# Dealing the next quad's projections out in 128-row halves

**Trace summary.** The page is one execution under the profiler, slowest core; times in us unless marked ns, Lnnn a source line. Parts: engine busy times, 40 slices in busy tenths (PEclk is TensorE's granted clock), DMA queues, the critical chain, the costliest instruction groups (busy, mean ns, idle before and its releaser), DMA issues. The chain is left out here.

```text
span 3016.9 us, 32787 instructions
## 1 busy us (share of the span) xinstructions
PE 2668.4 (88%) x13261; PEld 2220.1 (74%) x13261; DVE 1525.6 (51%) x2249; ACT 1175.6 (39%) x1477; POOL 378.2 (13%) x464
## 2 busy tenths in 40 slices
PE   7997899999999999997789999978899665489898
PEld 6876778878776787886668878767788544388797
DVE  4555454454443545544445554555555535735445
ACT  4533444344442444442444443434344323033343
POOL 0002300000011000000210000023492012500000
PEclk9998999999987999998889999979999777689899
DMA  7543345545431454552235545533356210034453
GB/s 216 184 157 112 98 135 186 185 159 187 141 107 53 162 190 159 182 187 86 89 98 182 187 158 186 171 95 115 98 184 193 70 42 28 1 126 160 135 192 135
DMA packets 314968, 417.05 MB, mean 138 GB/s; under 512 B 18761, under 2 KB 273090, under 8 KB 314818
## 3 DMA queue, kind: packets, MB, share of 16 engines
q1 hardware_dynamic: 314818, 414.96, 42.7%
HBM read 413.87 MB, written 1.05 MB: 138 GB/s over the span
## 5 line engine op out<-in xcount | busy, mean ns | idle before, releaser
L378 DVE TENSOR_TENSOR wlo<-raw,whi 128x2048 fp32r<-128x2048 f32 (+3 forms) x402 | 913.6, 2278 | 717.0 <-ACT whi L370 716.8
L370 ACT ACTIVATE whi<-raw 128x2048 fp32r<-128x2048 f32 (+3 forms) x402 | 748.0, 1868 | 498.2 <-DMA raw<-in_ffn_w_dram 441.2
L476 PE MATMUL ps<-whi,xh 128*128 128x512 f32 (+4 forms) x2056 | 801.3, 390 | 94.8 <-DVE xl L1105 64.2
L477 PE MATMUL ps<-wlo,xh 128*128 128x512 f32 (+4 forms) x2056 | 790.3, 384 | 0.0
L478 PE MATMUL ps<-whi,xl 128*128 128x512 f32 (+4 forms) x2056 | 789.0, 384 | 0.0
L476 PEld LDWEIGHTS ps<-whi,xh 128*128 128x128 f32 x2056 | 407.4, 198 | 176.6 <-DVE xl L1105 70.3
L478 PEld LDWEIGHTS ps<-whi,xl 128*128 128x128 f32 x2056 | 406.2, 198 | 71.6
L477 PEld LDWEIGHTS ps<-wlo,xh 128*128 128x128 f32 x2056 | 407.7, 198 | 69.0
L476 PE MATMUL ps<-whi,oh 128*128 128x512 f32 x960 | 384.1, 400 | 3.6 <-DVE ol L1480 2.8
L478 PE MATMUL ps<-whi,ol 128*128 128x512 f32 x960 | 375.3, 391 | 0.0
L477 PE MATMUL ps<-wlo,oh 128*128 128x512 f32 x960 | 375.0, 391 | 0.0
(11 more groups left out here) (281 smaller groups left out, 2558.1 us busy)
## 6 DMA issues: line engine op xcount, KB each, us to landing
raw<-in_ffn_w_dram SPq DMA_DIRECT2D x352, 512.0 KB, 4.7
raw<-in_ffn_w_dram SPq DMA_DIRECT2D x88, 1024.0 KB, 4.9
raw<-in_w_ff_dram SPq DMA_DIRECT2D x32, 1024.0 KB, 5.3
raw<-in_w_out_dram SPq DMA_DIRECT2D x20, 1024.0 KB, 5.0
raw<-in_w_in_dram SPq DMA_DIRECT2D x20, 1024.0 KB, 5.1
raw<-in_dsa_w_in_dram SPq DMA_DIRECT2D x32, 512.0 KB, 4.7
raw<-in_dsa_w_in_dram SPq DMA_DIRECT2D x12, 1024.0 KB, 5.2
raw<-in_fox_w_in_dram SPq DMA_DIRECT2D x16, 512.0 KB, 4.4
```

What stands on the lines that cost most here:

```text
L370: act.activation(hi(u)[:, 0:w], raw[:, (slot[u] + 1) % SLOTS, 0:w], ACT.Copy).then_inc(sem("hi_ready"), 1)
L378: dve.tensor_tensor(lo(u)[:, 0:w], raw[:, (slot[u] + 1) % SLOTS, 0:w], hi(u)[:, 0:w].bitcast(F32), ALU.subtract).then_inc(sem("lo_ready"), 1)
L476: pe.matmul(o, ah, bh, start=start, stop=False, skip_group_check=True)
L477: pe.matmul(o, ah, bl, start=False, stop=False, skip_group_check=True)
```

**Old kernel.**

- time, median of 3 runs: 3008.84 us (3004.07 to 3015.06)
- the profiled execution: 3018.69 us, its span 3016.9 us
- TensorE (PE) busy: 2668.4 us, 88%
- VectorE (DVE) busy: 1525.6 us, 51%
- ScalarE (ACT) busy: 1175.6 us, 39%
- GpSimd (POOL) busy: 378.2 us, 13%
- granted TensorE clock, mean: 0.921
- TensorE waits for GpSimd's p, all stages: 70.1 us, 33 times

**Computes.**

```python
def causal_block_attention(q, k, v, scale, cum=None):
    for i in range(S // Q_BLOCK):                    # 2 blocks of 128 queries
        lo, hi = i * Q_BLOCK, (i + 1) * Q_BLOCK
        s = jnp.einsum('bqhd,bkhd->bhqk', q[:, lo:hi], k[:, :hi]) * scale
        ...
        p = jax.nn.softmax(jnp.where(mask, s, -jnp.inf), axis=-1)
        outs.append(jnp.einsum('bhqk,bkhd->bqhd', p, v[:, :hi]))

def fox_mixer(x, w_in, b_f, w_out):
    q, k, v, f = jnp.split(x @ w_in, [d, 2 * d, 3 * d], axis=-1)   # 16 heads of 64
    ...
    return o.reshape(B, S, d) @ w_out
```

**Patch.**

`proj` is split into its waits (`ahead_of`) and two halves (`part`), and the halves are placed apart in `quad`. The signal follows the second half.

```diff
                     def proj(q, j):
+                        ahead_of(q, j)
+                        part(q, j, 0)
+                        part(q, j, 1)
+
+                    def ahead_of(q, j):
 
                         v = unit_of(st, q, j)
                         unit_ready(pe, v)
...
-                        for t in range(NT):
-                            ...
-                        used(last)
+
+                    def part(q, j, t):
+
+                        v = unit_of(st, q, j)
+                        if mla and j == 0:
+                            last = token_major(pe, ps[:, t, 0:384], v, 0, 384, t, range(3), 384)
+                        elif mla:
+                            last = token_major(pe, ps[:, 2, t * 256:(t + 1) * 256], v, 0, 256, t, range(2), 256, k0=3)
+                        elif j == 2:
+                            last = token_major(pe, ps[:, 2, t * 256:(t + 1) * 256], v, 0, 256, t, range(KT), 256)
+                        else:
+                            last = wide(q, j, t)
+                        if t:
+                            used(last)
...
                         turn(q, 0)
                         if nxt:
-                            proj(q + 1, 0)
+                            ahead_of(q + 1, 0)
+                            part(q + 1, 0, 0)
                         scores(q, 0)
                         scores(q, 1)
                         turn(q, 1)
                         if nxt:
-                            proj(q + 1, 1)
+                            part(q + 1, 0, 1)
+                            ahead_of(q + 1, 1)
+                            part(q + 1, 1, 0)
                         pturn(q, 0)
                         pturn(q, 1)
                         scores(q, 2)
                         scores(q, 3)
+                        if nxt:
+                            part(q + 1, 1, 1)
                         values(q, 0)
                         values(q, 1)
                         if nxt:
-                            proj(q + 1, 2)
+                            ahead_of(q + 1, 2)
+                            part(q + 1, 2, 0)
                         pturn(q, 2)
                         pturn(q, 3)
+                        if nxt:
+                            part(q + 1, 2, 1)
                         values(q, 2)
                         values(q, 3)
```

**Forecast.** The prediction took TensorE to bound the twelve quads, with only holes counting. Dsa 11, fox 9, mla 9 and a lower clock 5 sum to 34 us, so 3008.8 becomes 3043 us, range 3023 to 3062.

**Outcome.** Slower: a run takes 1.4% more time than it did.

The changed kernel takes 3051.27 us (median of 4 runs, 3051.03 to 3056.20). The kernel before, with one more run beside it, has a median of 3011.95 us (4 runs). The ratio of the means is 1.0138, with a 95% interval of 1.0114 to 1.0163: slower by about 42 us. (The medians alone differ by 39 us. Against the eleven runs of the kernel before that stand beside the first experiments, median 3008.58 us, the difference is 43.)

A forecast was written before the change was run, and what follows sets the result against it.

The forecast's parts named there:

- TensorE is the limit in these quads: First three quads of each of four attention stages, twelve quads: TensorE almost packed, matmul work unchanged, so only holes count.
- The main cause: ScalarE copies the next quad's q and k when unit 1 is finished: Dsa and fox: ScalarE's in-order stream delays pT and exponentials, as unit 1 ends behind the transposes and scores.
- the hole before the value products grows from 1.03 to 2.7 us: Dsa quads: hole 1.7 us longer, 0.5 more before later transposes, 0.3 back; 1.9 x 6 = 11 us.
- Fox has more cover before: Fox stage: longer scores gave more cover before, so it loses about 3 x 3 = 9 us.
- Mla keeps the start of its first p chain: Mla stage: p chain start kept, but copies of units 1 and 2 precede pT and exponentials; 3 us a quad, 9 in all.
- A lower clock costs 5 us: TensorE: longer holes may lower the clock, as six transposes took 1.80 us against 0.82 after one hole; 5 us allowed.
- The terms for holes: The losses forecast for the attention stages without the clock allowance: dsa 11, fox 9 and mla 9 us.
- The sum: Whole program: 11 + 9 + 9 + 5 = 34 us lost, so 3008.8 becomes 3043 us.
- The other side: slack absorbs the late copies: Twelve quads: slack absorbs ScalarE's late copies, only covered holes count, 12 x 0.5 us back, about 3003 us; faster 0.05.

The follow-up runs named there:

- the first experiments: Four follow-ups run together: changed kernel with unit 1 whole 3016.09 us, pT copy first 3052.59, this quad first on three engines 2979.78; kernel before with those orders 2990.31.

**Why the prediction came out as it did.**

The forecast was 3043 us, in a range of 3023 to 3062, slower with a chance of 0.90; the measurement is 3051.27 us, about 42 us slower than before. The main cause is a queue on ScalarE. TensorE finishes unit 1, the second of the next quad's three weight units, about 4 us later; ScalarE waits for it to copy the next quad's q and k, and behind that copy, in its fixed order, stand this quad's copy of pT (the transposed p) and the exponentials of heads 2 and 3, for which TensorE then waits. With the second half of unit 1 alone put back, the kernel took 3016.09 us. The steps of the forecast, one by one:

- *TensorE is the limit in these quads, the amount of work is unchanged, and only holes count.* The direction holds: PE busy fills 73.0 of 77.1 us of the first dsa stretch before. But idle time is only 27 of the 45 us by which the four stretches grew; 18 us are the same matmuls taking longer (mean granted clock 0.87 to 0.84 in fox, 0.85 to 0.76 in mla).
- *The main cause: ScalarE copies the next quad's q and k when unit 1 is finished, and behind that in its fixed order stand the copy of pT and the exponentials; unit 1 now finishes behind the transposes and scores that used to cover this.* Shown. With only the second half of unit 1 put back ahead of the transposes, the ratio to the kernel before was 1.0025 instead of 1.0138, and the hole before the value products of a dsa quad fell from 2.55 to 1.03 us. With the halves left in place and this quad's work put ahead of the next quad's on the three other engines, the kernel took 2979.78 us. The same three orders took the kernel before to 2990.31 us: they gain some 18 us there and 71 in the changed kernel. Moving the pT copy alone left the changed kernel at 3052.59 us, as the exponentials behind the copies then made TensorE wait 2.91 us a little later.
- *In a dsa quad the hole before the value products grows from 1.03 to 2.7 us, with 0.5 us more before the next transposes and 0.3 us back at the last pT, 1.9 us a quad.* Measured in the second quad: holes of 2.55 and 0.38 us, the last 0.32 us gone, and 1.93 us in all (25.25 to 27.18). The other quads of the two dsa stages lost between 1.9 and 3.2 us. Together the six have 9 us more idle time where 11 were expected, and 5 us of longer matmuls.
- *Fox has more cover before and loses 3 us a quad, 9 us.* It has three holes of 2.55 us that were not there before, and 7 us more idle time in all. The stage lost 14 us, the other 7 in longer matmuls.
- *Mla keeps the start of its first p chain and loses 3 us a quad from the late copies of units 1 and 2.* The start was kept: ScalarE's first copy used to wait for the second turn and now waits for the second half of unit 0 just behind it, and the same TensorE work stands ahead of both. The wait for p still grew from 3.19 to 3.85 us, as only half of unit 1 is now left to fill it. The late copies are there: in the second quad the waits behind them are 0.57, 1.91 and 1.47 us. This stage lost 17.3 us instead of 9, of which 11 are idle time and 6 are longer matmuls.
- *A lower clock costs 5 us.* This is the term that was mis-sized. The terms for holes came to 29 us and measured 27; PE busy rose by 18.2 us for the same matmuls, against the 5 us allowed. The 5 us were an allowance from one slow stretch behind one hole. The 18.2 us are an upper bound for the clock, since busy time also grew where the clock did not fall: by 0.36 us in the second dsa quad, at a granted clock of 1.00 before and after. They are not a cost of halving as such: with the new orders of the other engines the halved kernel had 296.5 us of PE busy in the four stretches, less than the 304.9 before. Why the clock was lower stays open. In an mla quad slow matmuls follow waits of 3.85 and 1.47 us (six transposes in 1.80 us instead of 0.82, value products in 0.69 instead of 0.43), but not one of 1.91 us. In fox they come without a wait. And with the holes of dsa and fox filled by other matmuls the kernel still took 3052.07 us.
- *The sum.* The four stretches grew by 45 us in the traces where 34 were forecast, and the whole program by about 42. The terms for holes were right in sum partly by luck: dsa and fox were each 2 us too high and mla 2 us too low.
- *The other side: slack absorbs the late copies.* It did not. ScalarE is idle 7.29 us ahead of the copies, but that is idle time spent waiting in line, and it delays everything behind. The other road to a gain, covering the last pT with the second half of unit 2, is real but small: with the other engines' orders mended, the halved kernel took 2979.78 us and the unhalved 2990.31 us.

The Trainium skill states in "PSUM — Partial Sum Buffer", section "Engine vs sequencer instructions", that the queues of ScalarE, VectorE and GpSimd are strict first in, first out. The trace agrees: in the changed kernel ScalarE copied pT at 328.56 us, though the transposes it needs had ended by 321.9.

**What to carry to other kernels.**

When a producer's last piece is moved later, look not at its own consumer but at everything that stands behind that consumer's wait in the fixed orders of the other engines; here the q and k copies were in no hurry, and what starved was the softmax behind them. Breaking work into smaller fillers paid here only once nothing urgent stood behind the signals at its end: the same halves cost 42 us with the old orders and gained about 10 us once each engine did the current quad's work first. Moving a single item, the pT copy, out of the line moved the hole to the next item in it (3052.59 us). Moving the whole chain on all three engines mended it (2979.78 us); whether ScalarE's order alone would have been enough was not tested.

**What the runs showed of the hardware.**

TensorE's granted clock fell in fox without a hole in front of it. In the changed kernel's second fox quad it had no wait recorded since 869.46 us. It ran the transposes of p at 890.46 us and the scores of heads 2 and 3, half of which are products over 16 rows, at the short times (0.69 us for a pair of these); then the next ones took 1.22 us, and the projection behind them was slow as well:

```profile
894.11 1.06 PE L1764 MATMUL ps<-qkT 64*128 64x256 f32 x2
895.10 1.22 PE L1767 MATMUL ps<-cum,ident 16*128 16x256 f32 x2
896.25 0.80 PE L476 MATMUL ps<-whi,xh 128*128 128x512 f32 x1
```

The granted clock over stretches of the changed kernel: mla turn and projections, mla wait, mla transposes and scores behind the wait, and the fox stretch above (length, PE busy, clock, DMA share, GB/s):

```profile
1487.83:1491.00 3.17, 3.17 (x24) 1.00 0.00 0
1491.10:1494.90 3.80, 0.04 (x1) 1.00 0.23 71
1494.99:1498.60 3.61, 3.51 (x13) 0.53 0.00 0
894.11:901.40 7.29, 7.29 (x17) 0.53 0.00 0
```

0.53 is nearly the lower level, 1.2 of 2.4 GHz. In mla it fell after a wait of 3.85 us, in fox after 3.6 us of transposes and scores with no wait recorded. The halved kernel with the new orders of the other engines shows it for a whole stage. No wait is recorded in its fox stretch, whose busy time equals its length, yet its granted clock is 0.90:

```profile
824.85:924.62 99.77, 99.77 (x517) 76.08 (x517) 41.53 (x111) 35.13 (x76) 11.52 (x24) 0.90 0.29 95
```

Two of its quads took 31.75 and 31.66 us and the middle one 36.36 us, with the same work. So in this kernel idle time alone does not tell where the clock will fall. Nor does one hole tell it. With only ScalarE's pT copy moved ahead, two dsa quads had the same wait of 2.91 us at the same place. In the one shown with that experiment six transposes then took 1.80 us, the granted clock over the quad was 0.88, and it took 29.44 us. In the other, the third of the second dsa stage, the transposes kept their short time, the clock was 1.00, and it took 27.43 us with 0.41 us more idle time:

```profile
2132.27 0.52 PE L1775 MATMUL ps<-ident,pr 128*128 128x128 f32 x3 [2.91 <-POOL pr L680]
```

The Trainium skill, in "TensorE: Matmul & The Clock Gate", section "What's actually happening", has the clock at two levels and dependent on how busy the array has been; the two levels agree with these rows.
